# Two layers of a hybrid attention and expert trunk: merging and routing by groups of tiles, with expert slots running beneath the later groups

## The chip, the core and the metric

The kernel runs on one core of a Trainium2 chip. The metric is the device time of one execution in microseconds. A core has TensorE (PE, matmuls, with a row PEld for its weight loads), VectorE (DVE), ScalarE (ACT), GpSimd (POOL) and SyncE (SP, which only issues transfers here). Each engine works through its own list in order and waits on semaphores; transfers run on 16 DMA engines.

## The reference

Five tiles of 128 tokens (tile 0: a context prefix; tiles 1 to 4: 512 latent tokens) pass two layers with shared weights, model width 1024, all in fp32. In short:

```python
def layer(x, cond, lw, rope, ctx_cache):
    sh1, sc1, g1, sh2, sc2, g2 = jnp.split(jax.nn.silu(cond) @ lw['w_mod'] + lw['b_mod'], 6, axis=-1)
    h = rmsnorm(x, lw['g_attn_norm']) * (1 + sc1) + sh1
    mix, new_ctx = branches(h, lw, rope, ctx_cache)      # latent attention, chunked gMLP, windowed GQA;
    x = x + g1 * mix                                     # merged by sigmoid gates, then @ w_out
    h = rmsnorm(x, lw['g_ffn_norm']) * (1 + sc2) + sh2
    x = x + g2 * peer(h, lw['w_pq'], lw['peer_keys'], lw['peer_u'], lw['peer_v'])
```

`peer` is the expert part. Of 16384 experts a token chooses 16 in each of 8 heads, through two top-16 lists over 128 product keys and a top-16 of their 256 sums. For each chosen expert the token takes a dot product with a row of `peer_u`, a GELU, a softmax gate, and adds that multiple of a row of `peer_v`. So a tile has 8 x 16 = 128 slots, and a slot is one chosen expert for each of 128 tokens.

## The kernel before

One table holds the rows of `peer_u` and `peer_v` side by side, so a slot is one indirect gather on POOL's queue (L442) of 128 rows of 8 KB, 1 MB, into one of 8 ring buffers. All engines run a hardware loop over the two layers, and inside it a list `STEPS` that is written out by hand and the same for all engines.

The dense stages of a layer, each over all five tiles before the next begins, are: modulation (`mod`, 12 blocks of columns, L493), first norm and transposes (`hT`), input projections (L473) with their norms, attention (scores, `PT` transposes, `O`; maxima at L1119, exponentials at L829, copies of transposed probabilities at L1133 on DVE), merging, and routing. Merging takes for each of 6 column blocks and each tile a gate block of 8 matmuls (`g`, L473) and a projection of 4 (`p`, L645); then come the output projection (`o`, L656), the second norm and its transposes. Routing is 16 query blocks (`pq`, L664) and 16 score blocks (`sc`, L676) over all tiles. The fp32 matmuls leave two records each in the trace. Weights come in 74 units of up to 1 MB through a ring of `NU = 5` buffers on SP's queue (L397); a unit is loaded when the last user of the buffer's old unit is done.

The expert stage follows, tile after tile, in a loop of four turns of 32 slots, with pairs of slots (`GRP = 2`):
- DVE waits for the gathers of a pair and forms two dot products (L1299), then multiplies the GELU of the pair before with its gates (L1309): `if g:` stands behind the dots of group `g` and makes the weights of group `g - 1`.
- ACT applies the GELU (L881) and builds a diagonal matrix from each weight (L888).
- PE adds `diag @ rows` to the tile's accumulator, two matmuls of 128x128 by 512 columns per slot (L697), and lets the buffer go (`slot_used`).
- POOL issues the gather of the slot that comes 8 later (L442).
- Between the pairs DVE chooses the experts of the next turn, in pieces (`choose_keys`, `choose_pairs`, `choose_rows`, `choose_gates`, L1200 to L1261).

The sums at a tile's end are opened and closed by matmuls with zeros (L692, L700). ACT and POOL issue the transfers of constants, modulation rows, caches and the input; the modulation of a layer stands at its beginning.

Of the kernel before, what the change touches and what calls it, by code (L numbers as in the profile page):

```python
# [27 lines left out]

# [10 lines left out]
NU = 5  # L45
# [18 lines left out]
WTOTAL = _at  # L64


HEAD = 12 - NT


def tensor_steps():  # L70

    s = []
    for b in range(12):
        s += [("mod", b)]
        s += [("hT", 0, b - HEAD)] if b >= HEAD else []
    s += [("kv", i) for i in range(NT)] + [("cq", i) for i in range(NT)]

    s += [("ckvT", 0)]
    for i in range(NKT):
        s += [("ukv", i, 0), ("ukv", i, 1)]  # L80
        s += [("ckvT", i + 1)] if i + 1 < NT else [("cqT", i + 1 - NT)]
        s += [("kaT", i - 1)] if i else []
        s += [("u", i)] if i < NT else [("uq", i - NT, 0), ("uq", i - NT, 1)]
    s += [("kaT", NKT - 1)]
    for i in range(NKT - NT, NT):
        s += [("cqT", i + 1)] if i + 1 < NT else []
        s += [("uq", i, 0), ("uq", i, 1)]
    s += [("v", i) for i in range(NT)] + [("kc", i) for i in range(NT)]
    s += [("vm", i) for i in range(NT)]
    for i in range(NT):  # L90
        s += [("qc", i)] + {2: [("kcT", 0), ("kcT", 1)], 3: [("kcT", 2), ("kcT", 3), ("kcT", 4)]}.get(i, [])
    n = 2 * H * NT
    s += [("qT", 0)]
    for u in range(n + 2):
        if u < n:
            s += [("s", u)]
        if 1 <= u <= n:
            s += [("PT", u - 1)]
        if u % H == 5 and u + 3 < n:
            s += [("qT", u // H + 1)]  # L100
        if u >= 2:
            s += [("O", u - 2)]
            if u - 2 > 2 * H and (u - 2) % (2 * H) == 1:
                s += [("oT", (u - 2) // (2 * H) - 1, j) for j in range(2)]
    s += [("oT", NT - 1, j) for j in range(2)]
    for bc in range(6):
        for i in range(NT):
            s += [("g", bc, i), ("p", bc, i)]
    s += [("mT", 0)]
    for i in range(NT):  # L110
        s += [("o", i, 0)] + ([("mT", i + 1)] if i + 1 < NT else []) + [("o", i, 1)]
        s += [("hT", 1, i - 1)] if i else []
    s += [("hT", 1, NT - 1)]
    for q in range(16):
        s += [("pq", q)]
        s += [("sc", q - 1)] if q else []
# [1307 lines left out]
```

## Time and profile before

| | us |
|---|---|
| median of 3 runs | 5882.52 |
| the runs | 5893.99, 5882.26, 5882.52 |
| span of the profiled execution, first to last instruction | 5888.0 |
| busy: PE, DVE, POOL, ACT | 4851.9, 3117.5, 1547.3, 1068.8 |
| gathers: DMA_INDIRECT instructions, MB moved by their queue | 1280, 1344.88 |

The profile gives no time of its own for the profiled execution beside its span; of the three runs only the 5893.99 is longer than that span, by 6.0 us. The span is 0.09% above the median. Busy times are sums over stages in which different engines set the pace, so the stages have to be read one by one.

### The profile page before, as it was taken

How to read it: one execution, taken by the hardware profiler on the slowest of the kernel's cores; microseconds unless marked ns; L12 is line 12 of the kernel's file. 1: busy time of each engine (PE TensorE's matmuls, PEld its weight loads, DVE VectorE, ACT ScalarE, POOL GpSimd, SP SyncE). 2: the span in 40 equal slices, each digit the busy share in tenths (PEclk: the TensorE clock that was granted, in tenths of full speed). 3: DMA queues.
4: the chain of work that ended last, by engine and by line, in shares of the span. 5: the costliest groups of instructions: out<-in, count | busy, mean ns of one | idle time of the engine just before them, and what ended most of it. 6: DMA issues, size and time to landing. Idle time of an engine off the chain costs nothing.

```text
span 5888.0 us, 54180 instructions
## 1 busy us (share of the span) xinstructions
PE 4851.9 (82%) x13846; PEld 2304.7 (39%) x13846; DVE 3117.5 (53%) x7277; ACT 1068.8 (18%) x2738; POOL 1547.3 (26%) x1465
## 2 busy tenths in 40 slices
PE   9999999967777777777799999999777777777776
PEld 3578544522222222222235784445222222222222
DVE  2454112176676677676625541122666676676775
ACT  0223100122111211211102220011221121211211
POOL 0200000034334334443302000000333443434443
PEclk9989999999999999999999999999999999999999
DMA  6110111199999999999861002112999999999998
GB/s 260 49 37 1 75 50 72 67 382 372 379 372 368 387 377 386 393 374 381 346 247 57 20 1 75 65 65 100 383 371 388 359 378 379 379 377 387 376 378 338
DMA packets 213890, 1509.10 MB, mean 256 GB/s; under 512 B 24652, under 2 KB 26316, under 8 KB 33996
## 3 DMA queue, kind: packets, MB, share of 16 engines
q0 software_dynamic: 185040, 1344.88, 58.0%
q1 hardware_dynamic: 20880, 141.57, 6.2%
q10 hardware_dynamic: 7800, 20.57, 1.0%
q8 instruction: 84, 1.38, 0.1%
q14 instruction: 86, 0.70, 0.0%
HBM read 1503.65 MB, written 3.28 MB: 256 GB/s over the span
## 4 chain that ended last, share of the span: by engine, by line
PE 44%; DMA 22%; DVE 20%; issue 7%; DVEq 3%; POOL 2%; ACT 1%; ACTq 0%; POOLq 0%
DMA arena<-in_experts,arena 21%; PE ps L473 12%; DVE sq L1299 11%; PE ps L697 7%; PE ps L664 4%; PE ps L645 3%; PE ps L594 3%; PE ps L622 2%; PE ps L656 2%; POOL arena L442 2%; PE ps L493 2%; DVE arena L1202 2%; PE ps L606 2%; DVE arena L1205 1%; DVE arena L1203 1%
## 5 line engine op out<-in xcount | busy, mean ns | idle before, releaser
L697 PE MATMUL ps<-arena 128*128 128x512 f32 x5120 | 2539.0, 645 | 972.0 <-ACT arena L888 934.3
L1299 DVE CUSTOM_DVE_ANT_0 sq<-arena,z 128x1024 f32<-128x1024 f32 x1280 | 1569.8, 1226 | 1024.3 <-DMA arena<-in_experts,arena 957.8
L442 POOL DMA_INDIRECT arena<-in_experts,arena x1280 | 1418.6, 1108 | 2408.2 <-PE ps L697 1980.5
L697 PEld LDWEIGHTS ps<-arena 128*128 128x128 f32 x5120 | 995.3, 203 | 2514.8 <-ACT arena L888 1398.3
L473 PE MATMUL ps<-arena 128*128 128x512 f32 (+3 forms) x1920 | 757.8, 551 | 0.0
L881 ACT ACTIVATE arena<-arena 128x2 f32<-128x2 f32 x640 | 130.1, 204 | 2704.3 <-DVE arena L1299 2704.3
L426 POOL TENSOR_SCALAR ss<-ss 128x1 f32<-128x1 f32 (+3 forms) x86 | 29.7, 345 | 1846.7 <-DVE ss L961 1328.5
L473 PEld LDWEIGHTS ps<-arena 128*128 128x128 f32 x1920 | 364.2, 191 | 370.4 <-issue 336.7
L888 ACT ACTIVATE arena<-ident,arena 128x128 f32<-128x128 f32 x1280 | 439.5, 393 | 128.3 <-DVE arena L1309 127.7
L664 PE MATMUL ps<-arena 128*128 128x128 f32 (+1 forms) x992 | 268.2, 429 | 2.5 <-ACTq L745 2.5
L1119 DVE TENSOR_REDUCE negm<-ps 128x1 f32<-128x768 f32 (+4 forms) x160 | 118.9, 744 | 264.7 <-PE ps L601 164.0
L645 PE MATMUL ps<-arena,z 128*128 128x512 f32 x480 | 215.8, 592 | 0.0
L1160 DVE TENSOR_TENSOR sq<-ps,arena 128x512 f32<-128x512 f32 x40 | 27.7, 692 | 354.5 <-PE ps L645 354.5
L664 PEld LDWEIGHTS ps<-arena 128*128 128x128 f32 x992 | 150.8, 191 | 117.7 <-issue 117.7
L493 PE MATMUL ps<-arena,cond 128*2 128x512 f32 x384 | 176.1, 619 | 20.2 <-DMA arena<-in_weights 15.0
L829 ACT ACTIVATE arena<-ps,negm 128x768 f32<-128x768 f32 (+4 forms) x160 | 117.0, 731 | 360.8 <-DVE negm L1119 320.2
L1309 DVE TENSOR_TENSOR arena<-arena 128x2 f32<-128x2 f32 x640 | 102.4, 163 | 137.4 <-issue 92.1
L656 PE MATMUL ps<-arena 128*128 128x512 f32 x320 | 140.1, 593 | 2.4 <-issue 2.4
L850 ACT ACTIVATE arena<-ps 128x512 f32<-128x512 f32 x60 | 35.8, 597 | 563.7 <-PE ps L473 563.7
L645 PEld LDWEIGHTS ps<-arena,z 128*128 128x128 f32 x480 | 91.2, 190 | 114.8 <-issue 114.8
L1133 DVE COPY arena<-ps 128x768 f32<-128x768 f32 (+3 forms) x160 | 118.4, 740 | 12.4 <-PE ps L606 9.5
L1157 DVE TENSOR_TENSOR big<-ps,arena 128x512 f32<-128x512 f32 x20 | 13.8, 692 | 200.2 <-PE ps L645 200.2
(166 smaller groups left out, 3447.3 us busy)
## 6 DMA issues: line engine op xcount, KB each, us to landing
arena<-in_weights SPq DMA_DIRECT2D x122, 1024.0 KB, 6.8
arena<-in_experts,arena POOLq DMA_INDIRECT x1280
big<-mod_rows ACTq DMA_DIRECT2D x16, 512.0 KB, 8.6
arena<-in_weights SPq DMA_DIRECT2D x8, 576.0 KB, 4.5
arena<-in_weights SPq DMA_DIRECT2D x4, 768.0 KB, 4.7
arena<-in_weights SPq DMA_DIRECT2D x6, 512.0 KB, 4.2
big<-in_g_norm ACTq DMA_DIRECT2D x4, 512.0 KB, 12.4
x<-in_x_sample POOLq DMA_DIRECT2D x4, 512.0 KB, 5.9
```

The source lines that it names most:

```text
L442: pool.indirect_dma_start(out=ring[s % RING], out_offset=None, in_=ins["experts"], in_offset=bass.IndirectOffsetOnAxis(ap=ihead[:, s:s + 1 ...
L473: last = MM(dst[:, 0:cols], hT[:, k, i * P:(i + 1) * P], w[:, k % 4, :], start=k == 0, stop=k == DK - 1)
L493: last = MM(dst[0:2, :], cond[:, k, :], w[:, k % 4, :], start=k == 0, stop=k == DK - 1)
L594: last = MM(dst[:, c * P:(c + n) * P], q, kT[:, g, ks[c] * P:(ks[c] + n) * P], start=True, stop=not masks)
L645: last = MM(dst, oT[t][:, 4 * b + k, :], w[:, k, :], start=k == 0, stop=k == 3)
L656: last = MM(dst, mT[i % 2][:, k * P:(k + 1) * P], w[:, k % 4, :], start=k == 0, stop=k == DK - 1)
L664: last = MM(dst[:, a:b], w[:, i % 2 * 8 + k, :], hT[:, k, a:b], start=k == 0, stop=k == DK - 1)
L697: last = MM(a[:, c * 512:(c + 1) * 512], diag[s % RING], ring[s % RING][:, D + c * 512:D + (c + 1) * 512], start=False, stop=False)
L881: A(gel[:, g * GRP:(g + 1) * GRP], dots[:, g * GRP:(g + 1) * GRP], ACT.Gelu_apprx_tanh).then_inc(gel_ready.sem, 1)
L888: A(diag[s % RING], ident[:], ACT.Copy, scale=wts[:, s:s + 1]).then_inc(diag_ready.sem, 1)
L1119: V.tensor_reduce(negm[:, i:i + 1], pair_of(step)[:, 0:n], AX.X, ALU.max, negate=True).then_inc(max_ready.sem, 1)
L1299: last = V.tensor_tensor_reduce(out=sq[:], in0=ring[r][:, 0:D], in1=h2[:, i, :], scale=1.0, scalar=0.0, op0=ALU.mult, op1=ALU.add, accum_o ...
```

## The change

The list of work is now one `ITEMS` for the whole program, made by `schedule()` and unrolled, without hardware loops. What it does:
- Tiles are merged and routed in groups: tile 0, then tiles 1 and 2, then tiles 3 and 4. The pairs of slots of tile 0 are spread through the merging and routing of group 1, those of tile 1 through group 2, and those of tile 2 in layer 0 through the modulation of layer 1. The weights of merging and routing are loaded once for each group.
- While later groups hold their memory, there are fewer gather buffers: 4 for tile 0, 5 for tile 1, 8 from tile 2 on (`BUF`). The ring of weights has 3 buffers in place of 5.
- For each pair of slots the list has `E` (dots, and their product with the gate, on DVE; the tanh form of GELU on ACT), `Ewt` (weights on DVE, diagonals on ACT) and `Emm` (sums on PE). `Spread.group` puts them in the order E of pair k, Ewt of pair k-1, Emm of pair k-2.
- The sums are formed on quarters of the PE array, 64x64, eight matmuls a pair: two accumulators, one for each half of the token rows, one slot of a pair straight and the other crossed into the other half; `ex`, `sw`, `ea` and `ew` bring the halves together at the tile's end.
- Choosing is one piece of DVE work for a quarter of a tile's slots (`tk2`), after its keys (`tk1`) were chosen within the routing.
- Most transfers move from the ACT and POOL queues to SP, in the list's order. The second norm's root, formerly on POOL, is computed on DVE; the copy of transposed probabilities moves from DVE to ACT; sigmoids are formed from tanh.

```diff
-NU = 5
+NU = 3
...
+GROUPS = {0: (0,), 1: (1, 2), 2: (3, 4)}
...
+    def group(self):
+        if self.later:
+            self.items += self.later.pop(0)
+        self.items.append(("E", self.dotted))
+        self.dotted += 1
+        if self.dotted - self.weighted > 1:
+            self.weigh()
+        if self.weighted - self.added > 1:
+            self.add()
...
+def schedule():
+    s = Spread()
+    s.items += [("start",), ("consts", 0)] + mod_items(0)
+    for l in range(L):
+        s.items += norm_and_inputs(l) + attention(l) + merge(l, 0)
+        r = route(l, 0, 0)
+        at = r.index(("pq", l, 0, 6))
+        s.items += r[:at]
+        s.stretch(r[at:], 6)
+        s.stretch(merge(l, 1) + route(l, 1), NGRP - SEAM - 12)
+        s.stretch(choose(l, 1), 6)
+        late = merge(l, 2) + route(l, 2)
+        s.stretch(late[:8], SEAM + 4)
+        s.stretch(choose(l, 2) + late[8:], NGRP - 14)
+        s.stretch([], 12)
+        s.stretch(choose(l, 3), 16)
+        beneath = [("consts", 1)] + mod_items(1) if l == 0 else []
+        s.stretch(beneath, NGRP - 16)
+        s.stretch(choose(l, 4), 16)
+        s.stretch([], 2 * NGRP - 18)
+        s.flush()
+    return s.items
...
+NBUF = 8
+BUF = []
+for _l, _t in ETILES:
+    BUF += [(s % 4 if _t == 0 else s % 5 if _t == 1 else (s + 3) % 5 if _t == 2 and s < 2 else (s + 3) % NBUF if _t == 2 else (s + 3) % NBUF) for s in range(SLOTS)]
+SAME, TURN_OF = {}, {}
...
# POOL
+                        if SAME[n] is not None:
+                            pool.wait_ge(slot_used, SAME[n] + 1)
...
# PE, Emm
+                        for odd in range(2):
+                            for h in range(2):
+                                lo, to = 64 * h, 64 * (h ^ odd)
+                                last = MM(acc[h][to:to + 64, c * 512:(c + 1) * 512], diag[(n + odd) % 4][lo:lo + 64, lo:lo + 64],
+                                          ring[BUF[n + odd]][lo:lo + 64, D + c * 512:D + (c + 1) * 512], start=s == 0, stop=s == SLOTS - 2)
+                    last.then_inc(slot_used, 2)
...
# ACT, E and Ewt
+                    A(dsq[:, c:c + GRP], dots[:, c:c + GRP], ACT.Square, scale=(GELU_A * GELU_B) ** 0.5)
+                    A(dlin[:, c:c + GRP], dots[:, c:c + GRP], ACT.Copy, scale=GELU_A)
+                    act.drain()
+                    for s in range(c, c + GRP):
+                        last = A(dth[:, s:s + 1], dsq[:, s:s + 1], ACT.Tanh, scale=dots[:, s:s + 1], bias=dlin[:, s:s + 1])
+                    last.then_inc(tanh_done, 1)
...
+                        A(diag[n % 4], ident[:], ACT.Copy, scale=wts[:, n % 8:n % 8 + 1]).then_inc(diag_done, 1)
...
# DVE, E and Ewt
+                    for n in range(n0, n0 + GRP):
+                        dve.wait_ge(row_land[BUF[n]], 16 * TURN_OF[n])
+                        V.tensor_tensor_reduce(out=sq[:], in0=ring[BUF[n]][:, 0:D], in1=h2_of_slot(n), scale=1.0, scalar=0.0,
+                                               op0=ALU.mult, op1=ALU.add, accum_out=dots[:, n % 8:n % 8 + 1]).then_inc(dot_done, 1)
+                        dve.drain()
+                    s = n0 % SLOTS
+                    TT(dgate[:, c:c + GRP], dots[:, c:c + GRP], gate[n0 // SLOTS % 2][:, s:s + GRP], ALU.mult)
...
+                    dve.wait_ge(tanh_done, item[1] + 1)
+                    STT(wts[:, c:c + GRP], dth[:, c:c + GRP], 1.0, dgate[:, c:c + GRP], ALU.add, ALU.mult).then_inc(wts_done, 1)
```

The lines with `#` name the engine whose list the lines below belong to. `stretch(front, groups)` spreads so many calls of `group()` evenly through `front`, by TensorE costs that the list assumes (7.0 us for a gate block, 3.5 for a projection); `NGRP` is 64, the pairs of a tile. `SAME[n]` is the slot that last used the buffer of slot n.

## Rows read from the trace of the kernel before

**Rows 1.** DMA bandwidth of the core in 40 equal slices of the span.
```profile
GB/s 260 49 37 1 75 50 72 67 382 372 379 372 368 387 377 386 393 374 381 346 247 57 20 1 75 65 65 100 383 371 388 359 378 379 379 377 387 376 378 338
```
**Rows 2.** Windows: busy us and instructions by engine, PE clock granted, DMA share, GB/s.
```profile
core 0: us, PE busy (x) PEld busy (x) DVE busy (x) ACT busy (x) POOL busy (x), PEclk, DMA share, GB/s
300.00:600.00 300.00, 295.21 (x1720) 230.31 (x1720) 152.02 (x256) 84.62 (x179) 12.09 (x11) 0.95 0.05 18
1175.00:2940.00 1765.00, 1277.59 (x2596) 501.18 (x2595) 1194.23 (x2996) 343.55 (x1019) 698.11 (x632) 0.95 0.96 377
1183.00:1184.00 1.00, 1.00 (x2) 0.39 (x2) 0.85 (x6) 0.00 (x0) 0.00 (x0) 0.50 1.00 426
```
**Rows 3.** Chain of waits at the joints of the stages: start, us, what.
```profile
620.78 7.46 PE ps L473 x16
...
631.68 6.87 PE ps L473 x16
...
2936.95 1.73 PE ps L700 x4
...
3039.93 5.10 PE ps L473 x21
...
3548.64 3.56 PE ps L473 x6
...
5867.77 7.13 PE ps L697 x16
```
**Rows 4.** Chain of waits, one turn of the expert stage.
```profile
1244.63 1.24 DVE sq L1299
...
1246.05 0.17 DVE arena L1309
...
1246.77 2.00 PE ps L697 x4
...
1249.57 0.94 POOL arena L442
...
1251.29 8.21 DMA arena<-in_experts,arena
1259.52 1.23 DVE sq L1299
```
**Rows 5.** Timeline of POOL and DVE: two of four lone gathers of layer 0.
```profile
1103.31 1.09 POOL L442 DMA_INDIRECT arena<-in_experts,arena  x1 [91.86 <-DVEq L1268]
1109.06 1.22 DVE L1299 CUSTOM_DVE_ANT_0 sq<-arena,z 128x1024 f32<-128x1024 f32 x1 [6.29 <-DMA arena<-in_experts,arena]
...
1149.30 0.94 POOL L442 DMA_INDIRECT arena<-in_experts,arena  x1 [19.11 <-PEq L669]
1154.74 1.23 DVE L1299 CUSTOM_DVE_ANT_0 sq<-arena,z 128x1024 f32<-128x1024 f32 x1 [18.54 <-DMA arena<-in_experts,arena]
```
**Rows 6.** Timeline of DVE: the dot before the last one of rows 4.
```profile
1257.04 1.23 DVE L1299 CUSTOM_DVE_ANT_0 sq<-arena,z 128x1024 f32<-128x1024 f32 x1 [1.25 <-DMA arena<-in_experts,arena]
```
**Rows 7.** Groups of instructions by form: count, busy us, mean ns, idle before.
```profile
L888 ACT ACTIVATE arena<-ident,arena 128x128 f32<-128x128 f32 x1280 | 439.5, 393 | 128.3 <-DVE arena L1309 127.7 <-PE ps L697 0.4 <-issue 0.2
...
L881 ACT ACTIVATE arena<-arena 128x2 f32<-128x2 f32 x640 | 130.1, 204 | 2704.3 <-DVE arena L1299 2704.3
```
**Rows 8.** Timeline of PE in the expert stage: start, us, what, idle before.
```profile
1181.70 5.35 PE L697 MATMUL ps<-arena 128*128 128x512 f32 x8 [3.28 <-ACT arena L888]
...
1251.73 7.13 PE L697 MATMUL ps<-arena 128*128 128x512 f32 x16 [1.26 <-ACT arena L888]
```
**Rows 9.** Chain of waits: halves of choosing, and the dot behind each.
```profile
1193.85 0.34 DVEq L1201
...
1197.08 1.22 DVE sq L1299
...
1199.98 0.60 DVEq L1246
...
1202.22 1.23 DVE sq L1299
```
**Rows 10.** DMA issues: tensor, queue, count, KB each, median us to landing.
```profile
arena<-in_weights SPq DMA_DIRECT2D x122, 1024.0 KB, 6.8
```

More of the change, by code:

```diff
@@ L64 @@
 WTOTAL = _at
[L67 to L93, printed above, removed]
+NU = 3
@@ L150 @@
[L150 to L183 removed]
+            t, m, h = units[u - 2]
@@ new lines, in route, with choose @@
+def route(l, gid, early=None):
+    s = []
+    for q in range(17):
+        s += [("pq", l, gid, q)] if q < 16 else []
+        if q:
+            s += [("sc", l, gid, q - 1), ("tk1", l, gid, q - 1)]
+        if q and q % 4 == 0 and early is not None:
+            s += turn(l, early, q // 4 - 1)
+    return s
+def choose(l, t):
+    return [i for u in range(4) for i in turn(l, t, u)]
+GROUPS = {0: (0,), 1: (1, 2), 2: (3, 4)}
+LAST_GROUP = max(GROUPS)
+GROUP_OF = {t: g for g, ts in GROUPS.items() for t in ts}
@@ new lines @@
+LOADS = []
+LOAD_NO = {}
+FINAL_ITEM = {}
+for _it in ITEMS:
+    for _b in blocks_of(_it):
+        if _b not in LOAD_NO:
+            LOAD_NO[_b] = len(LOADS)
+            LOADS.append(_b)
+        FINAL_ITEM[_b] = _it
+NEXT_LOADS, SPACE, TURN = {}, [], []
+_lying = [None] * NU
+_turns = [0] * NU
+for _n, _b in enumerate(LOADS):
+    _r = min(range(NU), key=lambda r: -1 if _lying[r] is None else PLACE[FINAL_ITEM[_lying[r]]])
+    if _lying[_r] is not None:
+        NEXT_LOADS.setdefault(FINAL_ITEM[_lying[_r]], []).append(_n)
+    _lying[_r] = _b
+    _turns[_r] += 1
+    SPACE.append(_r)
+    TURN.append(_turns[_r])
@@ new lines, in build, with take @@
+        tmpk = [sq[:, 256 * r:256 * (r + 1)] for r in range(2)]
+        _e = [R0 + 22528]
+        def take(n):
+            _e[0] += n
+            return arena[:, _e[0] - n:_e[0]]
+        i16f = take(64)
+        cv = take(32)
+        ci = take(32).bitcast(U32)
+        cab = take(64).bitcast(U32)
+        cabf = take(64)
+        sel = take(64)
+        esum = take(8)
+        dots, dsq, dlin, dth, dgate, wts = (take(8) for _ in range(6))
+        assert _e[0] <= R0 + 22928
+        ps = ctx.enter_context(nc.psum_tensor("ps", [P, 8, 512], F32))
@@ new lines, in _, with weight, project @@
+            landed = set()
+            def weight(b):
+                if b not in landed:
+                    landed.add(b)
+                    n = LOAD_NO[b]
+                    pe.wait_ge(w_land[SPACE[n]], 16 * TURN[n])
+                return block_in(b)
+            def project(dst, lhs, blocks, cols):
+                for k in range(DK):
+                    w = weight(blocks[k // 4]).rearrange("p (k n) -> p k n", k=4)
+                    last = MM(dst[:, 0:cols], lhs[:, k, :], w[:, k % 4, :], start=k == 0, stop=k == DK - 1)
+                return last
```

2034 lines of the change are left out of this document (1029 added, 1005 removed).

## Prediction

> **What bounds the kernel now.** I read the profile from the coarse views to the fine ones: bandwidth by slices and busy time by stage, then the chain of waits at the joints between stages, then one turn of that chain in the expert stage, then single gathers, matmuls and the vector work of choosing experts.
>
> The bandwidth line [rows 1] has two plateaus of mostly 360 to 390 GB/s, one per layer, and valleys between them. The plateaus are the expert stage, in which each of 640 slots fetches 1 MB of expert rows; the valleys are the dense stages, where TensorE is busy 295 of 300 us and DMA 5% [rows 2]. The expert stage of layer 0 takes 1765 us for 320 pairs of slots, so 5.5 us a pair, at a DMA share of 0.96 [rows 2]. The chain at the joints [rows 3] gives the rest: the gate matmuls start at 620.78 and 3548.64, and the last sums end at 2938.7 and 5874.9. From the first gate matmul to the end of a layer it is 2318 and 2326 us. Between the layers, 2938.7 to 3039.9, lie 101 us of modulation and the first norm.
>
> One turn of the expert chain [rows 4] shows why the gathers keep DMA full. A dot starts at 1244.63, the matmul that it lets go starts at 1246.77 and takes 2.00 for the first slot, POOL issues the slot's next gathers from 1249.57, the one issued at 1251.29 lands after 8.21, and the dot starts at 1259.52. That is 14.9 us, in which three pairs pass, 4.96 each. Three, not four, because VectorE forms the weights of a pair only after the dots of the next pair (L1299, then L1309): of four pairs of buffers, one is always held back.
>
> **The change, part by part.**
>
> *Buffers beneath the later tiles.* The new list keeps this order on VectorE: dots of pair k, then the weights of pair k-1, and only then can the sum of pair k-1 run. But tile 0 has 4 buffers in place of 8, tile 1 has 5, and only tiles 2 to 4 have 8. With 4, a gather of pair k+2 needs the sum of pair k; that needs its weights, which VectorE forms after the dots of pair k+1, which must have landed. So one pair alone is in flight, and DMA stands still from its landing until the next sum is done. The period of a pair is then a plain sum of latencies:
> - from the end of the sum to the gather's issue 0.8 (1248.77 to 1249.57) [rows 4];
> - a lone gather, issue to dot: 5.75 for the first of four in the trace and 5.44 for the last [rows 5], say 5.6. The second of the pair follows by the landing distance of 2.5 (1257.04 [rows 6] to 1259.52 [rows 4]): 8.1. Bounds: 5.44 plus one issue of 0.94 on POOL [rows 4], 6.4, if two gathers don't slow each other; 8.21 [rows 4] plus 0.94, 9.2, if weight loads keep the queue full (and 8.2 for one gather);
> - from the last dot's start to the sum's start 2.14 now (1244.63 to 1246.77) [rows 4]. New in it: a product with the gate (like L1309, 0.17), four small ScalarE operations of 0.20 in place of one [rows 7], and both diagonals instead of one (0.39 each [rows 7]) before the sum starts. They overlap in part: 3.0, between 2.14 and 3.2;
> - the sum M. Now sixteen matmul records for four slots take 7.13 [rows 8]. The change issues sixteen records a pair, each on a quarter of the array. By the work in them they equal four full records, 2.0 [rows 4]; if none overlap they take 7.13. After an idle time of 3.28 us, eight records took 5.35, and the granted clock was 0.50, which is 1.2 of 2.4 GHz [rows 2, 8]; here TensorE idles longer than that before most sums. I take 3.0, nearer to the four full records, between full clock (2.0) and half clock (3.7).
>
> Together 0.8 + 8.1 + 3.0 + 3.0 = 14.9 us a pair with 4 buffers. With 5 buffers only the second slot of a pair waits for the last sum, the first was issued a period earlier: 0.8 + 5.6 + 3.0 + 3.0 = 12.4. Tile 0 costs 64 x 14.9 = 954 us, tile 1 64 x 12.4 = 794.
>
> The Trainium skill's "DMA: Bandwidth & Descriptors" (Anatomy of one DMA, SWDGE path) prices a gather from POOL at about 2.0 us plus its bytes at 436 GB/s, so 4.4 for one and 6.8 for a pair; the trace's lone gathers take 1.0 to 1.3 more, and by the page the whole sum would be about 320 us less, near 6860. I go by the rows.
>
> "TensorEngine Tiling (Array Packing)" of the Trainium skill (Tiling Modes, Key Properties) says that the four 64x64 tiles work in parallel and that a change of tiling mode drains the engine. No row here shows either; by that M would be 2.0 and the sum 256 us less, near 6920.
>
> *Dense work hidden.* Merging and routing of tiles 1 to 4 move beneath those pairs. A gate block is 6.87 of TensorE [rows 3] and a projection, with half as many matmuls, 3.43; between two sums the list puts about one of them. In a 14.9 us period TensorE has some 11.9 us until the next sum is ready, so they cost nothing. If that cover were gone, about 200 us per tile group would be paid, 800 in all.
>
> *Until the first gather.* Tile 0 alone is merged first: 6 x (6.87 + 3.43) = 62; two output blocks 14; transposes, copies and the norm about 14, an estimate from four full vector passes of 1.23 [rows 4] and some twenty short operations; the first five query blocks and their scores about 16; choosing a quarter of the experts 10.9, as two times 3.23 plus two times 2.24 [rows 9]; and 12 for the weight ring below. Together 129 us from the first gate matmul to the first gather.
>
> *Tiles 2 to 4.* Eight buffers again, three pairs in flight. Unrolling ends the loop joints, which pulls towards 4.96. Against it, choosing now stands on VectorE as one piece of 10.9 us [rows 9], longer than two pairs, where it was cut into pieces between the pairs; and at each tile's end VectorE waits for the last sum. I keep 5.5 (bounds 4.96 and 5.6): 192 x 5.5 = 1056 us. In layer 0 the modulation of layer 1 runs beneath it, 24 MB through the same full DMA at 2.5 a MB: 60 us.
>
> *Weight ring of 3 in place of 5.* A 1 MB block lands 6.8 us after its issue (median) [rows 10], and its half of a block of work lasts 3.43. A modulation step uses two blocks and frees them together, so the third buffer covers one half and each step waits about 3.4: 37 us over layer 0. At the joints of the projections I count 25 us a layer. Nothing hides these; the lower bound is nothing, if loads land sooner.
>
> *Weights loaded three times.* Gate, projection, output and query blocks are 30 MB, now loaded per group: 60 MB more a layer, 150 us of DMA at 2.5 a MB. The idle DMA of tiles 0 and 1 hides them (5 of 14.9 us are used). Without that cover, 300 us in all.
>
> *SP's queue.* Rows, caches, constants and stores move from the queues of ScalarE and POOL to SP, into the list's order, with their waits: for the last head transposes before the rows of the second half, for tile 0's last sum before a gate row. Behind each wait the next weight blocks; the wait at tile 0's end lasts a part of one period, and I count it within the ring's 25 us.
>
> *The rest at nothing.* The copy after the attention's transposes moves from VectorE to ScalarE, which is busy 85 of 300 us there while TensorE is busy 295 [rows 2]; uncovered, some 60 us a layer. The GELU from tanh and the sigmoids from tanh are in the ScalarE term above.
>
> *The sum.* Per layer 129 + 954 + 794 + 1056 = 2933. Layer 0: 2933 + 60 - 2318 = +675. Layer 1: 2933 - 2326 = +607. Between the layers about 25 us of norm and transposes stay of 101: -76. Ring: 37 + 25 + 25 = +87. From the span of 5888, which is 0.1% over the median of the runs: 5888 + 675 + 607 - 76 + 87 = 7181. I predict 7180.
>
> **The rivals.**
>
> *The gathers stay dense (faster).* If the two early tiles ran at the 5.5 us of a full DMA, they would cost 704 instead of 1748 a layer, and the time would be 7180 - 2 x 1044 = 5090. For it: DMA is the bound of this stage now, and at that pace the two tiles would hide the dense work of the other four. Against it: the order of the vector list allows one pair in flight. It decides where the mean period of these pairs falls below 8.6 us (13.65 less 1293/256); the lowest bounds of the rows give 10.8.
>
> *The quarter tiles do not overlap.* M is then 7.13, the periods 19.0 and 16.5, and in tiles 2 to 4 TensorE is the bound at about 7.3 a pair: 870 us more a layer, near 8920. For it: no row shows two records at once. Against it: the four follow each other on four different quarters.
>
> *Dense work lands in the period.* A sum queued behind a gate block that itself waits for weights pays for it: up to 800 more, near 8000. For it: TensorE takes its list in order and the ring is short. Against it: 6.87 fits into 11.9.
>
> *No difference.* Gains and losses could cancel by chance; nothing points there.
>
> **How the numbers follow.** My forecast has 0.76, the quarter tiles that do not overlap 0.10, the dense gathers 0.07, dense work in the period 0.06, no difference 0.01. With all lower bounds (periods 11.3 and 10.4, 4.96 a pair, no ring stalls, no price for modulation) the sum is about 6080; with the upper ones (16.9, 15.9 and 5.6) about 7920. The forecast's own range and the range given are 6200 to 8000, which takes in most of the third rival. A change of 0.2%, 12 us, is about what a measurement of this kernel can tell: faster 0.07, same 0.01, slower 0.92.
>
> **What would show it.** In tile 0's stretch the bandwidth should lie near 140 GB/s with gaps, in tile 1's near 170, in tiles 2 to 4 near 380. The chain of waits there should go gather, dot, weights, diagonal, sum, gather, with a period of 14 to 16 us. The sum's sixteen records should span 2 to 4 us, at a granted clock often near 0.5. Dense matmuls should lie inside the gaps. I would be wrong if gathers of three or four slots overlap in tile 0's stretch, if the sixteen records take 7, or if sums start late behind gate blocks.

## The result, and the profile after

| | before | after |
|---|---|---|
| median of 4 runs, us | 5888.26 | 7829.17 |
| lowest and highest, us | 5882.26, 5905.02 | 7825.71, 7832.91 |
| ratio, 95% interval | | 1.3295 [1.3262, 1.3327] |
| span of the profiled execution, us | 5888.0 | 7829.2 |

The change makes the kernel 33% slower. The forecast was 7180 in a range of 6200 to 8000: the direction was right, and the span of 7829.2 is 648 us over the 7181 of its sum.

The bandwidth in 40 slices of the kernel after, to be laid beside [rows 1]:
```profile
GB/s 184 60 5 145 161 189 177 161 140 170 207 201 192 191 293 378 293 357 351 363 146 53 1 174 170 182 162 166 137 175 209 206 174 183 308 362 289 362 362 325
```
The single plateau of a layer has become three steps: about 160 GB/s, about 195, and 290 to 378. The windows of layer 0, from the first to the last dot of tiles 0 to 4, and from there to the first dot of layer 1, show that the first two steps are tiles 0 and 1, and the third is tiles 2 to 4 (columns as in [rows 2]):
```profile
815.00:1856.00 1041.00, 515.92 (x1906) 224.46 (x1906) 347.94 (x1008) 120.58 (x452) 118.55 (x124) 0.72 0.44 166
1870.00:2713.00 843.00, 428.47 (x1648) 177.23 (x1648) 303.10 (x833) 116.47 (x429) 129.79 (x127) 0.71 0.52 193
2716.00:3183.00 467.00, 255.82 (x1212) 63.04 (x1211) 232.76 (x533) 99.80 (x384) 140.16 (x129) 0.78 0.86 337
3191.00:3606.00 415.00, 186.31 (x1012) 50.97 (x1016) 225.54 (x518) 99.89 (x384) 142.33 (x124) 0.70 0.85 325
3610.00:3982.00 372.00, 205.18 (x1028) 52.22 (x1020) 183.02 (x387) 99.52 (x380) 139.42 (x125) 0.67 0.94 356
3991.00:4695.00 704.00, 621.26 (x2839) 421.27 (x2840) 251.25 (x486) 184.60 (x372) 71.39 (x88) 0.92 0.19 69
```
A tile has 64 pairs, so 63 steps from pair to pair. Divided by 63, the windows of the five tiles give 16.5, 13.4, 7.4, 6.6 and 5.9 us a pair; in layer 1 it is 16.6, 13.4, 6.6, 6.5 and 5.9. Below, "period" is always this quotient for a tile's window. No engine is busy for even half of tile 0's time (TensorE 516 of 1041), and DMA's share is 0.44: nothing is full, so the time is in a chain. One turn of it, from the chain of waits in tile 0:
```profile
1501.68 1.23 DVE sq L1377
...
1504.71 3.73 PE ps L923 x16
...
1508.69 0.94 POOL arena L685
...
1509.93 6.83 DMA arena<-in_experts,arena
...
1516.78 1.23 DVE sq L1377
```
Sum, gather, dot, weights, sum: 15.1 us in which one pair passes, where in [rows 4] three passed in 14.9. From the dot to the sum it is 3.03, from the sum's end to the next pair's last dot 8.35, and the sum itself takes 3.73. This is one of the shorter turns: over the 62 turns of tile 0 in layer 0 the three parts take 3.45, 9.55 and 3.44 in the mean (middle values 3.03, 9.25 and 3.69). TensorE's granted clock before, during and after this sum, from the windows of the same stretch, and the sum in TensorE's timeline:
```profile
1495.00:1502.00 7.00, 2.81 (x15) 2.34 (x14) 1.55 (x3) 0.00 (x0) 0.13 (x1) 0.97 0.96 371
1502.00:1508.00 6.00, 3.29 (x16) 0.88 (x16) 3.74 (x18) 2.08 (x8) 0.00 (x0) 0.50 0.18 74
1508.00:1514.00 6.00, 4.52 (x24) 3.60 (x20) 0.52 (x3) 0.00 (x0) 1.87 (x2) 0.96 0.61 208
...
1504.71 3.69 PE L923 MATMUL ps<-arena 64*64 64x512 f32 x16 [6.89 <-ACT arena L1064]
```
The sum comes after 6.89 us of idling and runs at 0.50, 1.2 of 2.4 GHz; the dense work behind it is back at 0.96. Over all pairs, the windows of the sum's matmuls alone (columns: PE busy, weight loads, clock, DMA share, GB/s):
```profile
815.00:1856.00 1041.00, 213.12 (x992) 52.10 (x992) 0.72 0.44 166
1870.00:2713.00 843.00, 214.37 (x1008) 53.22 (x1008) 0.71 0.52 193
```
At sixteen records a sum that is 3.44 and 3.40 us; 47 of the 62 sums of tile 0 take more than 3.5.

Sometimes dense work gets in between. In the chain of waits in tile 1 two ScalarE copies for the dense work (L954) and a query block on TensorE (L897) stand between the diagonal and the sum (L923):
```profile
2320.01 1.82 ACT arena L954 x2
...
2321.93 6.50 PE ps L897 x16
2328.43 1.92 PE ps L923 x16
```
The diagonal is done at 2320.01, the sum starts at 2328.43.

### The profile page after: what moved, and what is told of

Read it like the earlier page. It is cut to its first block, busy times and chain, and to the rows that moved or that the text cites. A ratio compares the mean times of both kernels' runs of the same rounds, so it can differ in the third digit from the quotient of the medians.

```text
span 7829.2 us, 60633 instructions
## 1 busy us (share of the span) xinstructions
PE 4474.3 (57%) x19478; PEld 1990.5 (25%) x19478; DVE 3108.2 (40%) x7579; ACT 1460.2 (19%) x4870; POOL 1497.2 (19%) x1454
## 4 chain that ended last, share of the span: by engine, by line
DMA 36%; PE 33%; DVE 13%; ACT 7%; issue 6%; POOL 3%; DVEq 1%; ACTq 1%; SPq 0%; POOLq 0%
DMA arena<-in_experts,arena 34%; PE ps L923 16%; DVE sq L1377 7%; PE ps L707 5%; POOL arena L685 3%; ACT arena L1064 3%; PE ps L828 2%; ACT arena L1057 2%; DMA arena<-in_weights 2%; PE ps L851 2%; PE ps L724 2%; PE ps L841 1%; ACT arena L1053 1%; PE ps L897 1%; PE ps L886 1%
## 5 line engine op out<-in xcount | busy, mean ns | idle before, releaser
L923 PE MATMUL ps<-arena 64*64 64x512 f32 x10240 | 2017.5, 919 | 2970.6 <-ACT arena L1064 2969.8
L1377 DVE CUSTOM_DVE_ANT_0 sq<-arena 128x1024 f32<-128x1024 f32 x1280 | 1568.9, 1226 | 3180.5 <-DMA arena<-in_experts,arena 3153.4
L923 PEld LDWEIGHTS ps<-arena 64*64 64x64 f32 x10240 | 520.1, 189 | 4265.7 <-issue 4264.3
L707 PE MATMUL ps<-arena 128*128 128x512 f32 (+3 forms) x1920 | 792.2, 570 | 44.6 <-DMA arena<-in_weights 43.2
L707 PEld LDWEIGHTS ps<-arena 128*128 128x128 f32 x1920 | 373.9, 198 | 476.9 <-issue 428.6
L1057 ACT ACTIVATE arena<-arena 128x1 f32<-128x1 f32 x1280 | 425.4, 379 | 45.4 <-issue 1.4
L897 PE MATMUL ps<-arena 128*128 128x256 f32 (+1 forms) x1536 | 338.1, 380 | 98.8 <-ACT arena L1029 56.9
L897 PEld LDWEIGHTS ps<-arena 128*128 128x128 f32 x1536 | 283.9, 218 | 170.8 <-ACT arena L1029 62.2
L873 PE MATMUL ps<-arena 128*128 128x512 f32 x480 | 239.0, 643 | 0.0
L828 PE MATMUL ps<-arena 64*128 64x256 f32 (+4 forms) x640 | 210.8, 445 | 2.7 <-issue 2.3
L724 PE MATMUL ps<-arena,cond 128*2 128x512 f32 x384 | 175.1, 610 | 25.7 <-DMA arena<-in_weights 25.7
L851 PE MATMUL ps<-arena 128*128 128x64 f32 x1408 | 179.9, 274 | 0.0
L851 PEld LDWEIGHTS ps<-arena 128*128 128x128 f32 x1408 | 176.5, 197 | 0.9 <-issue 0.8
L886 PE MATMUL ps<-arena 128*128 128x512 f32 x320 | 152.1, 630 | 42.7 <-ACT arena L1025 37.5
L873 PEld LDWEIGHTS ps<-arena 128*128 128x128 f32 x480 | 95.8, 210 | 163.7 <-issue 163.7
L1125 DVE MAX8 arena<-arena 128x8 f32<-128x128 f32 (+1 forms) x240 | 79.5, 331 | 131.6 <-ACT arena L1035 126.6
```

The costliest lines, as they stand in the source:

```text
L707: last = MM(dst[:, 0:cols], lhs[:, k, :], w[:, k % 4, :], start=k == 0, stop=k == DK - 1)
L724: last = MM(dst[0:2, :], cond[:, k, :], w[:, k % 4, :], start=k == 0, stop=k == DK - 1)
L828: last = MM(dst[:, c * P:(c + n) * P], q, run[:, g, ks[c] * P:(ks[c] + n) * P], start=True, stop=not masks)
L851: last = MM(dst[:, h * 64:(h + 1) * 64], ptb(j)[:, k * P:(k + 1) * P], v, start=k == 0, stop=k == len(ks) - 1)
L873: last = MM(dst, oT(t)[:, 4 * (bc // 2) + k, :], w[:, k, :], start=k == 0, stop=k == 3)
L886: last = MM(dst, merged(t)[:, k * P:(k + 1) * P], w[:, k % 4, :], start=k == 0, stop=k == DK - 1)
```

## The experiments

The theory: the list holds one pair back (dots of pair k, then weights of pair k-1), so 4 buffers let one pair be in flight, and the period is a sum of latencies. The rivals: the dense work beneath and its loads set the periods; the half clock and the quarter sums set them. Then the term that was too small, and what a better list gives, were looked for.

**Weights right behind their own dots.**
```diff
-        if self.dotted - self.weighted > 1:
+        if self.dotted - self.weighted > 0:
             self.weigh()
```


> The one edit: VectorE forms the weights of a pair right behind that pair's own dots, no longer behind the dots of the next pair. Buffers, sums, order of the dense work, loads and queues stay. Theory (one pair too few in flight, held back by the order on VectorE): with 4 buffers two pairs are in flight instead of one, so the chain of 0.8 + 8.1 + 3.0 + 3.7 = 15.6 us is shared by two pairs; the period of tile 0 falls from 16.5 to 8 to 9.5 us, that of tile 1 from 13.3 to 7 to 8.5, tiles 2 to 4 from 6.5 to about 5.7. In all about (16.5 - 8.8 + 13.3 - 7.8) x 128 + 0.6 x 384 = 1900 us less: near 5950 us (5700 to 6300). Rival 1 (the periods of tiles 0 and 1 are set by the dense work, the weight loads and the ring of three between the sums): the periods stay above 14 and 11, the time at 7600 or more. Rival 2 (the half clock and the quarter-array sums set them): the same, 7500 or more.

Measured: 6100.87 us, 1.0366 [1.0326, 1.0407] of the kernel before. One character takes back 1728 of the 1941 us. Windows of tiles 0, 1 and 4:
```profile
818.00:1471.00 653.00, 444.98 (x1922) 202.50 (x1922) 348.05 (x1010) 129.13 (x454) 132.81 (x124) 0.84 0.69 264
1478.00:2026.00 548.00, 371.14 (x1656) 160.55 (x1656) 303.11 (x833) 124.88 (x429) 142.19 (x127) 0.82 0.78 298
...
2808.00:3131.00 323.00, 180.20 (x1028) 49.29 (x1032) 182.75 (x388) 107.05 (x383) 132.71 (x123) 0.78 0.99 409
```
The periods are 10.4, 8.7 and 5.1, from 16.5, 13.4 and 5.9, with the same buffers, sums, loads and dense work. Both rivals would have kept them. The granted clock over tile 0 is now 0.84 and its sums take 2.56 in the mean, which is 0.9 of the 6.1 us that tile 0 gains a pair. Tiles 0 and 1 stay over the expected 8 to 9.5 and 7 to 8.5, and the time over 5950, though within its range. The timeline of TensorE in tile 0 shows a part of why:
```profile
957.93 1.95 PE L923 MATMUL ps<-arena 64*64 64x512 f32 x16 [0.74 <-ACT arena L1064]
959.81 3.70 PE L873 MATMUL ps<-arena 128*128 128x512 f32 x8
963.35 7.03 PE L707 MATMUL ps<-arena 128*128 128x512 f32 x16
971.22 1.95 PE L923 MATMUL ps<-arena 64*64 64x512 f32 x16 [0.84 <-ACT arena L1064]
```
With two pairs in flight dense blocks can get into the period: here a projection and a gate block, 10.7 us, stand in TensorE's list between two sums. It is not all: the longest pieces in the chain of waits of tile 0 are gathers that land 12 to 14 us after their issue, with weight loads on the same DMA, and no run separates the two.

**Four buffers for tile 1 too.**
```diff
-s % 4 if _t == 0 else s % 5 if _t == 1 else (s + 3) % 5 if _t == 2 and s < 2 else ... (s + 3) % NBUF
+s % 4 if _t <= 1 or _t == 2 and s < 2 else (s + 2) % NBUF
```


> The one edit: tile 1 uses 4 buffers in turn, as tile 0, in place of 5 (tiles 2 to 4 keep 8, begun two further on in the ring). Theory (the number of buffers behind the held-back weights sets the period): tile 1 takes tile 0's period, 16.5 in place of 13.4 us, so 3.1 x 128 = 400 us more, near 8230 us (8100 to 8300). Rival (the work beneath sets the periods: tile 1 has other dense work beneath it than tile 0): within 60 us of the kernel after, 7830.

Measured: 8199.16 us, 1.3934 [1.3878, 1.3989] of the kernel before, so 370 more than the kernel after. The window of tile 1:
```profile
1874.00:2900.00 1026.00, 443.40 (x1648) 180.06 (x1648) 302.83 (x832) 116.49 (x429) 118.65 (x126) 0.67 0.43 158
```
Its period is 16.3, tile 0's, with the dense work of tile 1 beneath. The buffers and the order of the list set the period.

**Sums over the whole array.**
```diff
-                            for h in range(2):
-                                lo, to = 64 * h, 64 * (h ^ odd)
-                                last = MM(acc[h][to:to + 64, ...], diag[(n + odd) % 4][lo:lo + 64, lo:lo + 64], ring[BUF[n + odd]][lo:lo + 64, ...], ...)
+                            last = MM(acc[0][:, ...], diag[(n + odd) % 4], ring[BUF[n + odd]][:, ...], ...)
```


> The edit: the sum of a pair is made by four matmuls over the whole 128x128 array into one accumulator, no longer by eight on 64x64 quarters into four; what the quarters needed to be added across halves then is gone (its matmuls still run, their result is dropped), and the values computed are the same. Theory (four quarters run at once, so that eight quarter matmuls cost what two whole ones cost): M grows from 3.7 to between 5.35 (eight records after idle in the kernel before) and 7.4 (twice 3.7), so 1.6 to 3.7 us in each of the 256 pairs of tiles 0 and 1, and a third of it in the 384 others: 600 to 1400 us more, 8400 to 9200 us. Rival (quarters run one after the other, or a change of the tiling costs as much as they save): the same time as the kernel after or less, 7830 or under.

Measured: 8435.28 us, 1.4336 [1.4271, 1.4401] of the kernel before, 606 more than the kernel after. The window of the sums in tile 0:
```profile
822.00:1984.00 1162.00, 343.34 (x496) 133.75 (x496) 0.77 0.40 149
```
At eight records a pair that is 5.54 a sum in place of 3.44, and the period is 18.4 in place of 16.5. So sixteen records on quarters take less than eight on the whole array: the quarters do run at once, and they are worth 600 us here.

**Dense work ahead of the slots.** The list of the kernel after, with
```diff
-        s.items += r[:at]
-        s.stretch(r[at:], 6)
-        s.stretch(merge(l, 1) + route(l, 1), NGRP - SEAM - 12)
+        s.items += route(l, 0, 0)
+        s.items += merge(l, 1) + route(l, 1) + merge(l, 2) + route(l, 2)
+        s.stretch([], 6 + NGRP - SEAM - 12)
...
-        s.stretch(choose(l, 2) + late[8:], NGRP - 14)
+        s.stretch(choose(l, 2), NGRP - 14)
```
The rest of tile 0's own routing, too, moves ahead of the first pair.


> The edit: the list of the kernel after, but merging and routing of tiles 1 to 4 stand ahead of the first slot again, in their two groups (choosing of tiles 1 and 2 stays beneath slots). The buffers stay 4, 5 and 8 and the weights stay held back. Theory (the period of tiles 0 and 1 is the chain gather, dot, weights, sum; the dense work beneath is mostly hidden): the periods keep their medians, 16.0 and 12.7, and lose only the part of their means where dense work got into the chain (0.5 to 1 us a pair), so 60 to 130 us a layer come back, and the dense work is paid openly, 400 to 500 us a layer: 8450 to 8700 us. Rival (the dense work and its weight loads set the periods): the periods fall to 8 to 10 us and what was paid openly is given back: 7830 or less.

Measured: 8786.61 us, 1.4934 [1.4897, 1.4971] of the kernel before, 957 more than the kernel after, and over the 8450 to 8700 expected. Windows of tiles 0 and 1:
```profile
1371.00:2361.00 990.00, 225.29 (x992) 54.98 (x992) 219.96 (x512) 97.23 (x380) 116.11 (x124) 0.55 0.36 132
2375.00:3198.00 823.00, 229.00 (x1016) 57.14 (x1016) 225.55 (x519) 99.75 (x384) 118.97 (x127) 0.58 0.45 164
```
The first dot comes 556 us later (1371 against 815), and with nothing but sums on TensorE the periods are still 15.7 and 13.1. So the dense work beneath is mostly hidden: it costs 0.8 and 0.3 us a pair, 71 us a layer, against 556 paid openly. With the weights at once, hiding may gain nothing: in the first experiment tiles 0 and 1 take 653 + 548 = 1201 us, two tiles at the pace of its tile 4 would take 646, and the 555 between them are about the 556 that the dense work costs openly. That is an estimate; no run has the weights at once and the dense work ahead of the slots.

The 556 are not the price in the kernel before, where merging and routing of all five tiles lie in this window:
```profile
621.00:1175.00 554.00, 547.13 (x1637) 271.83 (x1636) 93.85 (x178) 56.20 (x81) 12.30 (x18) 1.00 0.18 68
```
In this experiment the same work, in three groups, takes 699 us of layer 0, from the first gate block at 665.1 to the end of the last score block at 1364.1. From 667 to 1371 TensorE is busy for 581 of 704 us, and waits 35 for ScalarE ahead of query blocks, 33 for the weights of gate blocks and projections, and 27 for VectorE's second norm. So in the new form the dense work itself takes some 150 us more in layer 0, and a list that only breaks even with this open price stays slower than the kernel before.

**TensorE kept at work until the sum.**
```diff
+                    if 0 < s < SLOTS - 2:
+                        pe.wait_ge(dot_done, min(n + 3, NSLOT))
+                        for a, b in ((0, 512), (512, 1024), (0, 256)):
+                            MM(acc[0][:, a:b], zeros[:], h2_of_slot(n)[:, a:b], start=False, stop=False)
```


> The edit: ahead of each sum but the first and last of a tile, and as soon as the first dot of the next pair is done, TensorE multiplies a block of zeros into the open accumulator (1280 columns of the whole array, values unchanged), so that it does not come to the sum from idle. Nothing else moves; the filler ends before the sum could start. Theory (the part of the miss in M is the half clock after idle): the granted clock during the sum rises to the full level, M falls from 3.7 to 2.0 us, so 1.7 x 256 + 0.57 x 384 = 650 us less at most; between 7150 and 7500 us. Rival 1 (the clock stays low with this filler): M stays 3.7 and the time at 7830 or above. Rival 2 (the half clock is the main cause of the whole loss): more than 1000 us less, under 6800.

Measured: 7590.39 us, 1.2891 [1.2838, 1.2944] of the kernel before, 239 less than the kernel after; 330 to 680 had been expected. Windows of the sums in tiles 0 and 1:
```profile
819.00:1820.00 1001.00, 150.81 (x992) 41.22 (x992) 0.82 0.46 173
1832.00:2647.00 815.00, 176.78 (x1008) 45.69 (x1008) 0.83 0.54 200
```
One sum in the chain of waits of tile 0, and the window around it:
```profile
1527.91 1.98 PE ps L929 x16
...
1527.00:1530.00 3.00, 2.25 (x18) 0.82 (x18) 2.40 (x14) 1.03 (x4) 0.00 (x0) 1.00 0.01 3
```
The mean clock rises from 0.72 to 0.82 and the sums fall from 3.44 and 3.40 to 2.43 and 2.81, many to the 1.98 shown, at the full clock; the periods fall by 0.6 and 0.4 only, less than the sums, and why is not shown. The half clock is a part of the miss, and not the main cause of the loss.

**Choosing in pieces.** Each quarter of a tile's choosing (`tk2`) is cut into five items, spread by `stretch` between the pairs:
```diff
-    return [i for u in range(4) for i in turn(l, t, u)]
+    return [i for u in range(4) for i in [("tk2p", l, t, u, p) for p in range(4)] + turn(l, t, u)]
```


> The one edit: each quarter of choosing a tile's experts on VectorE is cut into five pieces, laid between the pairs, where it stood as one piece of some 12 us (tile 0's own choosing is not cut). Nothing else of the kernel after is changed, the weights stay held back. Theory (the lumps make tiles 2 and 3 slower than tile 4, 6.5 against 5.86 a pair): tiles 2 and 3 come to about 5.9, so 0.6 x 64 x 4 = 160 us less, and tiles 0 and 1 gain 0 to 20: near 7670 us (7620 to 7740). Rival (the lumps are covered by landed slots, and what tiles 2 and 3 lose is the wait at their ends or the loads beneath): within 30 us of the kernel after.

Measured: 7686.61 us, 1.3057 [1.3026, 1.3089] of the kernel before, 143 less than the kernel after. Windows of tiles 2 and 3:
```profile
2693.00:3135.00 442.00, 263.78 (x1212) 63.10 (x1211) 233.66 (x535) 99.76 (x384) 142.63 (x129) 0.80 0.91 356
3143.00:3529.00 386.00, 200.08 (x1012) 52.09 (x1016) 225.88 (x519) 99.87 (x384) 133.89 (x124) 0.67 0.92 349
```
The periods are 7.0 and 6.1, from 7.4 and 6.6: as expected, but not down to 5.9.

**Both together, and spread wider.**

> Two edits together: the weights of a pair right behind its own dots (as in e1_weights_at_once) and choosing cut into five pieces (as in e7_split_choosing). Theory: the lumps cost tiles 2 and 3 of e1_weights_at_once 0.6 us a pair against its tile 4 (5.65 and 5.08), and they are what is left there: 6100 - 0.6 x 64 x 4 = 5950 us (5900 to 6010). Rival (with three or four pairs in flight the lumps are covered, and another thing, loads or tile ends, makes tiles 2 and 3 slower): within 30 us of 6100.

Measured: 6101.08 us, 1.0364 [1.0338, 1.039] of the kernel before: nothing beyond the first experiment, so the expected 5950 failed, and the time is the rival's. The first dots of five pairs, from the chain of waits in tile 3:
```profile
2507.62 1.22 DVE sq L1384
...
2511.97 1.22 DVE sq L1384
...
2520.93 1.22 DVE sq L1384
...
2527.26 1.23 DVE sq L1384
...
2536.62 1.23 DVE sq L1384
```
With only the smallest piece between them (two operations of 0.18) two pairs are 4.35 apart on VectorE (two dots, and a wait for ScalarE's tanh); with the larger pieces 6.3 to 9.4, pair after pair, over the 4.97 in which two gathers land (the middle value of the steps in tile 4 of the first experiment, at a DMA share of 0.99). In small pieces the same work in the same sixteen pairs still fills VectorE. So choosing was then spread over 50 pairs, between dots and weights; the modulation of layer 1 moved from beneath tile 2 to beneath tile 4:
```diff
-        s.stretch(choose(l, 3), 16)
+        s.between(choose(l, 3), 50)
...
-        s.stretch(choose(l, 4), 16)
+        s.between(choose(l, 4), 50)
```


> As e8_at_once_split (weights right behind their own dots, choosing in pieces), and choosing for tiles 3 and 4 is spread over 50 pairs instead of 16, its pieces between the dots and the weights, where VectorE waited for the tanh; the modulation of layer 1 moves beneath tile 4. Theory (in e8_at_once_split the pieces still filled VectorE in the 16 pairs where they lay: 4.4 us of dots and wait, and 3 us of choosing, over the 4.97 of DMA): tiles 2 and 3 come to 5.1 to 5.2 from 5.65, 60 to 70 us a layer: 5960 to 6000 us. Rival (loads and tile ends keep tiles 2 and 3 slow): within 30 us of 6100. In neither case below the kernel before: tiles 0 and 1 keep 10.3 and 8.6.

Measured: 5978.9 us, 1.0165 [1.014, 1.019] of the kernel before. Tiles 2 and 3 of layer 1, free of the modulation:
```profile
4973.00:5300.00 327.00, 183.04 (x1028) 49.25 (x1032) 224.39 (x519) 106.85 (x384) 146.14 (x129) 0.77 1.01 412
5302.00:5629.00 327.00, 189.67 (x1028) 50.80 (x1032) 224.48 (x519) 107.79 (x387) 142.31 (x128) 0.72 1.00 410
```
Both periods are 5.2, with DMA full, where e8_at_once_split has 5.7 in both. These two tiles gain 64 us a layer, so spreading alone accounts for the 122 us between the two runs, and the rival of e8_at_once_split (loads and tile ends) falls. What is left against the kernel before lies ahead of tile 2: its first dot comes at 2019.6 in layer 0, in the kernel before at 1882.4.

**The sum ahead of the dense block.** As e8_at_once_split, with
```diff
-        if self.weighted - self.added > 1:
+        if self.weighted - self.added > 0:
             self.add()
```


> As e8_at_once_split, and a pair's sum stands in the list right behind that pair's own weights, no longer one pair later: on TensorE the dense block that stood ahead of a sum now stands behind it. Theory (what keeps tiles 0 and 1 of e1_weights_at_once at 10.3 and 8.65 us, over the 7.8 of two pairs in flight, is the sum queued behind a dense block of 7 to 9 us): the sum starts as soon as its diagonals are there, and the periods fall by 1 to 2 us: 130 to 250 us less than e8_at_once_split, 5700 to 5820. Rival (VectorE then waits for the dense block that comes after the sum, so the dots are late in place of the sums, or TensorE's work as a whole fills the period): no gain, within 40 us of e8_at_once_split, or slower.

Measured: 7007.36 us, 1.1913 [1.1886, 1.194] of the kernel before. The theory fell, and the rival was right: tiles 0 and 1 go from 10.4 and 8.5 a pair in e8_at_once_split to 13.7 and 12.0. TensorE's timeline in tile 0:
```profile
1215.53 3.69 PE L923 MATMUL ps<-arena 64*64 64x512 f32 x16 [6.43 <-ACT arena L1064]
1219.15 2.22 PE L879 MATMUL ps<-ident,arena 128*128 128x128 f32 x16
1221.66 7.10 PE L886 MATMUL ps<-arena 128*128 128x512 f32 x16 [0.29 <-ACT arena L1025]
1235.12 3.69 PE L923 MATMUL ps<-arena 64*64 64x512 f32 x16 [6.36 <-ACT arena L1064]
```
VectorE now waits for the dense block that TensorE runs behind the sum before it forms the next dots: sum, dense block, dots and weights follow each other in one row, and TensorE idles 6.4 us ahead of both sums shown. Beneath dense work the lag between weights and sum, unlike the one between dots and weights, does its work. Where nothing dense lies beneath, it costs a little: tile 4 goes from 5.1 to 5.0, and tiles 2 and 3 of layer 1 from 5.7 to 5.5.

**The same two edits in the kernel before.** In its loop body the block `if g:` moves ahead of the dots of group `g`:
```diff
+                            if g:
+                                dve.wait_ge(gel_ready.sem, ...)
+                                TT(wts[:, a:b], gel[:, a:b], ghead[:, a:b], ALU.mult).then_inc(wts_ready.sem, 1)
                             if g < NGRP:
                                 for s in range(g * GRP, (g + 1) * GRP):
```


> The kernel before, with one edit: in its loop body VectorE forms the weights of a pair ahead of the dots of the next pair instead of behind them (a piece of choosing experts now stands between the dots of a pair and its weights). Theory (of four pairs of buffers one is held back by that order; three in flight give 5.5 us a pair, four are enough to fill DMA, as the 5.08 of tile 4 in e1_weights_at_once shows): a pair comes down to 5.0 to 5.2, so 0.3 to 0.5 us x 640 = 190 to 320 us less than the kernel before: 5570 to 5700 us. Rival (at a DMA share of 0.96 the kernel before is bound by the transfers, or its loop joints and pieces of choosing set the period): within 40 us of 5887.

Measured: 5849.19 us, 0.9938 [0.9916, 0.9959] of the kernel before. A gain, but of 34 us and not of 190 to 320. The second dots of three pairs, from the chain of waits in tile 2:
```profile
1963.09 1.23 DVE sq L1305
...
1970.16 1.23 DVE sq L1305
...
1976.53 1.23 DVE sq L1305
```
These pairs, each with a piece of choosing between its dots and its weights, are 7.1 and 6.4 apart, over the 4.97 of their transfers, and seven of sixteen pairs have a piece. So the pieces were laid one pair apart:
```diff
-                            if g in (1, 2):
+                            if g in (1, 3):
...
-                            elif g in (3, 4):
+                            elif g in (5, 7):
...
-                            elif g in (5, 6):
+                            elif g in (9, 11):
```
The seventh piece moves from behind pair 8 to pair 12, and with it ScalarE's exponential (5 to 8) and the copy of the next turn's indices and gates (9 to 12).


> As e12_before_at_once (the kernel before, weights ahead of the next pair's dots), and the seven pieces of choosing, which stood behind the dots of pairs 1 to 6 and 8 of a turn of sixteen, stand behind pairs 1, 3, 5, 7, 9, 11 and 12. Theory (in e12_before_at_once the pairs with a piece take 6.4 us on VectorE, two dots of 1.35 and a piece of 3.7, in a row, longer than the buffered slots can cover; the others run at the 4.97 of the transfers): two pairs with one piece take 9.1 on VectorE, under the 9.94 of their transfers, so nearly all pairs run at 5.0 to 5.1: 0.35 to 0.45 x 640 = 220 to 290 us less than 5849, near 5600 us (5560 to 5640). Rival (something else in the loop holds it, its joints or the way POOL issues gathers): within 40 us of 5849.

> The kernel before with the spreading of choosing alone; the weights stay behind the next pair's dots. Theory A (the pieces in a row are what keeps the kernel before at 5.5 us a pair; three pairs in flight at 14.9 us are just enough for 4.97): 5600 to 5700 us. Theory B (one pair held back is the larger part): 5800 or more, and only e13_before_both gains.

Measured: 5789.27 us with both edits, 0.9845 [0.9816, 0.9875] of the kernel before, the fastest version here; 5864.73 with the spreading alone, 0.9968 [0.9947, 0.999]. The two edits give 34 and 18 us alone and 93 together: each is worth more where the other is made too. Theory A of the spreading alone is refuted. But 5600 was not reached: 60 us less than with the first edit alone lie between the theory's 220 to 290 and the rival's 40. In layer 0 from 1850 to 2180 the window with both edits is:
```profile
1850.00:2180.00 330.00, 246.10 (x507) 97.44 (x506) 235.32 (x593) 60.29 (x198) 138.12 (x125) 0.95 0.99 397
```
DMA has work in 0.99 of the time, but moves 397 GB/s where tiles 2 and 3 of e11_at_once_spread, at 1.00 and 1.01, move 410 and 412. In layer 1 it is the same (390 to 399). Why its engines carry less per busy time stays open.

## Why the prediction was right, and where its sum was short

*One pair in flight:* right, and shown: letting the weights go at once takes back most of the loss, and taking one buffer from tile 1 gives it tile 0's period.

*Tile 0, 14.9 us:* 16.5 measured in the mean (the middle value is 15.9), and all its terms were short in the mean of the 62 turns: issue and landing were given as 8.9 and took 9.55; dot to sum was given as 3.0 and took 3.45; **M was given as 3.0 and took 3.44.** For M the prediction named the half clock of [rows 8] as its upper bound, 3.7, and chose nearer to the full clock; 47 of the 62 sums take more than 3.5, so the upper bound was the rule. Without dense work (the fourth experiment) the three are 9.23, 3.03 and 225.29 / 62 = 3.63: dot to sum is then as given, so its excess is dense work that got in between, while landing and M stay over. Why a pair lands later than the lone gathers of [rows 5] and the landing distance gave is not shown.

*Dense work hidden:* nearly. It was costed at nothing and takes 0.8 us a pair of tile 0 and 0.3 of tile 1, 142 us in both layers; openly it costs 957 more, where the prediction put 800.

*Tile 1, 12.4:* 13.4 measured, by the same terms: 6.57, 3.36 and 3.40 in the mean, where 6.4, 3.0 and 3.0 had been given.

*Tiles 2 to 4, 5.5:* 7.4, 6.6 and 5.9 in layer 0, all above the upper bound of 5.6. This is the step that failed outright: (7.4 + 6.6 + 5.9 - 3 x 5.5) x 64 is 218 us in layer 0, where 60 had been given, for the modulation; in layer 1, with no modulation beneath, 6.6, 6.5 and 5.9 make 161, where nothing had been given. The prediction did name the choosing as one piece of 10.9, and still kept 5.5; cutting it up gives back 143 us over both layers. And a longer dot-to-sum and M make three pairs pass in 16.9 where 14.9 had passed; in the chain of waits in tile 4 one turn is
```profile
3808.98 1.23 DVE sq L1377
...
3812.00 3.72 PE ps L923 x16
...
3817.70 8.15 DMA arena<-in_experts,arena
3825.88 1.23 DVE sq L1377
```
That is 5.6 a pair even without choosing. With four pairs in flight (the first experiment) the same latency fits, and the period is 5.1 at a DMA share of 0.99.

*Summed up:* from the first dot to the last sum, layer 0 takes 3991 - 815 = 3176 and layer 1 7829 - 4695 = 3134, where the prediction had 954 + 794 + 1056 + 60 = 2864 and 2804. These 312 and 330 are the 648 that were missing, but for 6. From a tile's first dot to the next tile's, the 312 are 101 in tile 0, 52 in tile 1 and 159 in tiles 2 to 4: half of what was missing lies where the full DMA was expected to rule. That 7829 still fell into the range, near its upper end, is in part luck: the upper bounds add up to 7920, tiles 2 to 4 went beyond theirs, and tile 1, at 13.4 of 15.9, left room.

*Start, ring and queues:* right in sum. The first dot was due at 621 + 129 + 62 + 5.6 = 817 and came at 815.0; the first gate block began at 667.4, some 9 late, and what followed was 12 shorter. What TensorE waited for weights, from the view of TensorE's waits over the whole span (us in total, times, longest; L707 are the projections and gate blocks, L724 the modulation):
```profile
PE ps L707 <- DMA arena<-in_weights: 43.2, 15, 11.2
...
PE ps L724 <- DMA arena<-in_weights: 25.7, 12, 6.3
```
It is 69 us, where 87 were given for the ring of 3, besides 12 a layer within the 129. Between 815 and 2716, in tiles 0 and 1 of layer 0, TensorE does not wait for weights once, though they are loaded there for later groups; they add to the bandwidth, 166 and 193 GB/s where 140 and 170 had been forecast.

*The rivals.* "The gathers stay dense" needed a period below 8.6 and got 16.5 and 13.4. "The quarter tiles do not overlap" needed an M of 7.13. In the turn shown sixteen quarter records take 3.7 at a granted clock of 0.50, and in the fifth experiment 1.98 at 1.00, just the 2.00 of four whole records in [rows 4]. By "TensorEngine Tiling (Array Packing)" of the Trainium skill (Tiling Modes), the four 64x64 tiles work in parallel; the trace agrees, by this 1.98 against 2.00, and the whole-array experiment shows what it is worth. No run isolates what a change of tiling mode costs; in the chain of tile 1 above the sum starts at 2328.43, when the query block before it ends. "Dense work in the period" happens, as in the chain of tile 1 above, at 142 us instead of 800.

By "DMA: Bandwidth & Descriptors" of the Trainium skill (Anatomy of one DMA, SWDGE path), at about 2.0 us plus the bytes at 436 GB/s, a pair of gathers would land in an estimated 6.8 us. The trace differs: in the turn shown the second slot landed 6.83 us after its own issue and 8.07 after the first one's (1508.69 to 1516.76), so the sum by the page, 6860, would have been further off than the one forecast.

## What to carry to other kernels

When buffers are few, count the pairs that the order of the list lets be in flight, not the buffers: a lag of one item between the dots of a pair and the work that frees its buffers costs a whole pair of buffers, and here removing it was worth 1728 us. If the period is a chain of latencies with idle engines, take TensorE's time in it at the clock that it has after idling. Work that is cut up to lie beneath a full DMA has to be spread so that no stretch of a few pairs holds more of it than the transfers of those pairs last: with DMA nearly full, cutting it finer in the same place gave nothing, and spreading it, into VectorE's waits, gave 122 us. And compare hidden work with its price in the old form: here the form that can be hidden took 699 us in the open, where the old one took some 550.

## What was not expected of the hardware

- Multiplying zeros ahead of the sums made the kernel faster, by 239 us: the granted clock over tile 0 went from 0.72 to 0.82 and many sums from 3.7 to 1.98 us, although TensorE did more.
- DMA at a share of 0.99 moved 397 GB/s in one kernel and 410 at 1.00 in another, in gathers of the same size. The share says that an engine has work, not that it is at its peak.
